# A transformer block's adaLN units placed anew, its modulation in two halves, and every engine's order laid anew

### What is the reference?

```python
D_MODEL, SEQ, CTX_LEN, FFN_HIDDEN = 1024, 1024, 256, 2816
...
        ada = jax.nn.silu(c) @ w_ada[l] + b_ada[l]
        ada_c = jax.nn.silu(c_ctx) @ w_ada[l] + b_ada[l]
        sh1, sc1, gt1, sh2, sc2, gt2 = jnp.split(ada[:, None, :], 6, axis=-1)
        h = modulate(rmsnorm(x, g_pre_mix[l]), sh1, sc1)
        hc = modulate(rmsnorm(ctx, g_pre_mix[l]), sh1c, sc1c)
        q, k, v, gq, gk, gv, gg, zf, zb = split_columns(h @ w_in[l])
...
        attn_lat = window_attention(q_h, k_h, v_h, kc_h, vc_h, attn_sink[l])
...
        gla_lat = gla_output(o_f + flip(o_b), gg, g_gla_norm[l])
        y = jnp.concatenate([attn_lat, gla_lat], axis=-1) @ w_out[l]
        x = x + gt1 * rmsnorm(y, g_post_mix[l])
        f = swiglu(modulate(rmsnorm(x, g_pre_ffn[l]), sh2, sc2), w_ffn_in[l], w_ffn_out[l])
        x = x + gt2 * rmsnorm(f, g_post_ffn[l])
```

### What was edited?

The eight early units get eight places of their own (the attention's and the GLA's memory, not yet in use, among them), so that no load waits for another unit to be used. They are computed in the order 0, 4, 1, 5, 2, 6, 3, 7, shift and scale in turn, and turned into two banks. The modulation's factors are made in two halves (`mod`), the exact projection waits for the second half of the tokens only in its middle, and the keep-warm ahead of the first projection stands behind the last turn. AdaLN units 22 and 23 go behind the far states and among the output projection; the wait for the last unit moves from `post_mix` to `out`. Two output weights go into the token buffers, and FFN loads may start once their token buffers are free. The keep-warm runs go from 14 to 4 and 6 to 4 rounds. Every engine has a written-out order, and the order of loads is new.

```diff
+ADA_ORDER = [u + w * (ADA_FIRST // 2) for u in range(ADA_FIRST // 2) for w in range(2)]
...
-KEEP_WARM = {"start": 15, "first norm": 6, "mixed": 14, "second norm": 6}
...
-    placed = []
-
-    def put(stage, tasks):
-
-        at = WHEN[stage]
-        first, distance = at if isinstance(at, tuple) else (at, 1)
-        placed.extend((first + distance * n, task) for n, task in enumerate(tasks))
-
-    put("ada first", [("ada", u) for u in range(ADA_FIRST)])
-    put("ada turn", [("ada turn", u) for u in range(ADA_FIRST)])
-    put("square first", [("square", s) for s in NEAR[:3]])
-    put("stat first", [("stat", s) for s in NEAR[:3]])
-    put("warm", [("keep warm", "first norm")])
...
+KEEP_WARM = {"start": 15, "first norm": 6, "mixed": 4, "second norm": 4}
...
+PE_STEPS = [
+    ("keep warm", "start"), ("gates stack",), ("ada", 0), ("ada turn", 0), ("ada", 4), ("ada turn", 4), ("stat", 1), ("h", 1), ("ada", 1),
+    ("stat", 0), ("ada", 5), ("ada", 2), ("ada turn", 1), ("h", 0), ("ada turn", 5), ("ada turn", 2), ("ada", 6), ("ada", 3), ("ada turn", 6),
+    ("stat", 2), ("ada", 7), ("ada turn", 3), ("ada turn", 7), ("keep warm", "first norm"), ("proj", "q0", 1), ("proj", "kv", 1), ("proj", "kv", 0),
+    ("stat", 3), ("proj", "kv", 2), ("stat", 4), ("ada", 8), ("proj", "q1", 1), ("ada row", 8), ("ada", 9), ("proj", "kv", 3), ("ada row", 9),
+    ("h", 2), ("proj", "kv", 4), ("proj", "gkz", 1), ("ada", 10), ("split", "kv"), ("proj", "gkz", 0), ("ada row", 10), ("ada", 11),
...
+    ("state", 6, 1), ("own values", 3), ("state", 7, 1), ("ada", 22), ("inter", 0), ("state", 8, 1), ("ada", 23), ("state", 9, 1), ("wo", 0),
+    ("ada row", 22), ("mix turn", 1), ("inter", 1), ("wo", 2), ("mix turn", 2), ("wo", 1), ("split", "wo1"), ("split", "wo2"), ("wo", 3),
+    ("keep warm", "mixed"), ("ada row", 23), ("h2 turn",), ("keep warm", "second norm"), ("f in", 0, 0), ("h", 8), ("f in", 0, 1), ("f in", 1, 0),
+    ("f turn", 0), ("h", 9), ("f in", 1, 1), ("f down", 0), ("f turn", 1), ("f in", 2, 0), ("f in", 2, 1), ("f down", 1), ("f turn", 2),
...
+ACT_STEPS = [
+    ("square", 1), ("ada", 0), ("ada", 4), ("stat", 1), ("square", 0), ("ada", 1), ("gates stack",), ("ada", 5), ("ada", 2), ("stat", 0),
+    ("square", 2), ("ada", 6), ("ada", 3), ("ada load first", 0), ("ada", 7), ("stat", 2), ("h", 1), ("h hi", 1), ("ada load first", 1), ("h", 0),
+    ("split", "kv"), ("h hi", 0), ("proj", "q0", 1), ("square", 3), ("h", 2), ("h hi", 2), ("proj", "kv", 1), ("square", 4), ("proj", "kv", 0),
...
+DVE_STEPS = [
+    ("gates stack",), ("stat", 1), ("stat", 0), ("mod", 0), ("h", 1), ("h", 0), ("mod", 1), ("stat", 2), ("h", 2), ("h lo", 1), ("split low", "kv"),
+    ("h lo", 0), ("square", 3), ("h lo", 2), ("square", 4), ("stat", 3), ("h", 3), ("stat", 4), ("ada", 8), ("h", 4), ("h lo", 3), ("ada", 9),
+    ("h lo", 4), ("ada row", 8), ("split low", "gkz"), ("ada row", 9), ("ada", 10), ("ada", 11), ("k split", 1), ("ada row", 10), ("k split", 0),
...
-    ("constant", "cols"), ("ada", 2), ("ada", 0), ("ada", 1), ("constant", "sink"), ("constant", "identity"),
-    ("x", OWN), ("x", PREV), ("constant", "gates2"), ("x", NEXT), ("ada", 3), ("ada", 4),
-    ("constant", "gain"), ("ada", 5), ("ada", 6), ("ada", 7), ("unit", "kv"), ("constant", "bias"),
-    ("unit", "q0"), ("x", CTX0), ("constant", "consts"), ("constant", "post mix"), ("x", CTX1), ("constant", "rope"),
...
+    ("constant", "sink"), ("constant", "identity"), ("constant", "gates2"), ("constant", "cols"), ("ada", 4), ("x", 1), ("x", 0), ("ada", 0),
+    ("ada", 6), ("ada", 1), ("ada", 5), ("x", 2), ("ada", 2), ("ada", 3), ("ada", 7), ("constant", "rope"), ("unit", "q0"), ("unit", "kv"),
+    ("constant", "gain"), ("x", 3), ("x", 4), ("constant", "bias"), ("unit", "q1"), ("constant", "post mix"), ("unit", "gkz"), ("constant", "consts"),
+    ("unit", "gq"), ("unit", "gv0"), ("unit", "gg0"), ("unit", "gv1"), ("unit", "gkz far"), ("x", 5), ("x", 6), ("x", 7), ("x", 8), ("unit", "gg1"),
+    ("x", 9), ("unit", "gv0 far"), ("unit", "gv1 far"), ("constant", "post ffn"), ("constant", "x own"), ("unit", "wo0"), ("unit", "wo1"),
...
+    F_AT = [n * FPIECE for n in [1, 4, 0, 2, 3] + list(range(5, F_RAWS))]
...
-        if n >= 5:
-            memory, at = (ada_rounded if memory is arena_r else ada_plain), (n - 5) * KT * NARROW
-        else:
-            at = base + n * RW
+        at = F_AT[n - 2] if n >= 5 else base + n * RW
...
-    ADA_PLACE = {u: (("ada", 0), ("ada", 1), ("w", RAW[1]), ("w", HIGH[1]))[u % 4] for u in range(ADA_FIRST)}
+    ADA_PLACE = dict(zip(ADA_ORDER, [("ada", 0), ("ada", 1), ("att", 0), ("att", 1), ("att", 2), ("gla", 0), ("w", RAW[1]), ("w", HIGH[1])]))
     ADA_PLACE.update({u: ("ada", u % 2) for u in range(ADA_FIRST, ADA)})
...
-    ada_ps = flat[:, 7 * 512:7 * 512 + 32]
+    ada_ps = [ps[:, bank, 0:16] for bank in (7, 4)]
...
+    def tokens_free(n):
+
+        buffers = [(F_AT[n] // FPIECE * 2 + m) % 5 for m in range(2)]
+        return projected.sem, projected.at([p for p in PROJ if BUFFER[p[1]] in buffers and p[0] not in EXACT][-1])
...
             elif UNIT_PLACE[u] in LATE:
-                sp.wait_ge(*ada_done(ADA - 1))
+                sp.wait_ge(*tokens_free(UNIT_PLACE[u] - 2))
...
+            elif n + 2 in LATE:
+                sp.wait_ge(*unit_done([u for u in UNITS if n + 2 in (UNIT_PLACE[u], UNIT_HIGH.get(u))][-1]))
             elif n < F_TOKENS:
-
-                sp.wait_ge(projected.sem, projected.at(LAST_PROJ))
+                sp.wait_ge(*tokens_free(n))
...
+            m = ADA_ORDER.index(u)
+            if m == 0:
                 pe.wait_ge(con_in.sem, 16)
+            if m == ADA_FIRST // 2:
+                pe.wait_ge(gates_ready.sem, 1)
             pe.wait_ge(ada_rows.sem, ada_rows.at(("ada", u)))
             for n in range(2):
-                c = 2 * (2 * u + n)
-                mm = pe.matmul(ada_ps[:, c:c + 2], acc[:, u % 2, n * P:(n + 1) * P], con[:, C_SEL:C_SEL + 2], start=True, stop=True)
+                c = 2 * (2 * (u % 2) + u // 4 * 4 + n)
+                mm = pe.matmul(ada_ps[m // 4][:, c:c + 2], acc[:, m % 2, n * P:(n + 1) * P], con[:, C_SEL:C_SEL + 2], start=True, stop=True)
             mm.then_inc(ada_turned.sem, 1)
 
         def stat(s):
...
             if u in EXACT:
                 pe.wait_ge(h_first.sem, h_first.at(("h", s)))
-                pe.wait_ge(h_second.sem, h_second.at(("h", s)))
                 pe.wait_ge(*unit_in(u))
                 for k in range(KT):
+                    if k == KT // 2:
+                        pe.wait_ge(h_second.sem, h_second.at(("h", s)))
                     mm = pe.matmul(ps[:, p % 2, 0:n], h_own[:, k, :], place(UNIT_PLACE[u], n, arena)[:, k, :], start=(k == 0), stop=(k == KT - 1))
...
-            act.wait_ge(mod_ready.sem, 1)
+            act.wait_ge(mod_ready.sem, 2)
...
-        def mod():
-
-            dve.wait_ge(ada_turned.sem, ada_turned.last)
-            own.made(dve.tensor_tensor(B1[:, :, :], ada_ps.rearrange("p (n w) -> p n w", w=2),
-                                       cols[:, 32:48].unsqueeze(2).broadcast_to([P, 16, 2]), ALU.add))
+        def mod(half):
+            k = slice(4 * half, 4 * half + 4)
+            dve.wait_ge(ada_turned.sem, 4 * (half + 1))
+            own.made(dve.tensor_tensor(B1[:, :, :].rearrange("p (m k) w -> p m k w", m=2)[:, :, k, :],
+                                       ada_ps[half].rearrange("p (m k w) -> p m k w", m=2, w=2),
+                                       cols[:, 32:48].rearrange("p (m k) -> p m k", m=2)[:, :, k].unsqueeze(3).broadcast_to([P, 2, 4, 2]), ALU.add))
             own.wait()
-            dve.scalar_tensor_tensor(A1[:, :, :], B1[:, 8:16, :], 1.0, cols[:, 16:24].unsqueeze(2).broadcast_to([P, 8, 2]),
+            dve.scalar_tensor_tensor(A1[:, k, :], B1[:, 8 + 4 * half:12 + 4 * half, :], 1.0, cols[:, 16 + 4 * half:20 + 4 * half].unsqueeze(2).broadcast_to([P, 4, 2]),
                                      ALU.add, ALU.mult).then_inc(mod_ready.sem, 1)
-            dve.wait_ge(mod_ready.sem, 1)
+            dve.wait_ge(mod_ready.sem, half + 1)
 
...
-            dve.wait_ge(ada_kept.sem, ada_kept.last)
+            dve.wait_ge(ada_kept.sem, ada_kept.at(("ada", ADA_FIRST + D // NARROW - 1)))
...
         def out():
+            dve.wait_ge(ada_kept.sem, ada_kept.last)
...
```

More of the change, by code:

```diff
@@ L770, in steps_of @@
+STEPS = PE_STEPS
 def steps_of(engine):
-    def at(placed):
-        kind = placed[1][0]
-        return placed[0] + WHEN.get(f"{engine} {GROUP.get(kind, kind)}", 0) + MOVED.get((engine, *placed[1]), 0)
-    return [task for _, task in sorted(PLACED, key=at)]
+    return {"ACT": ACT_STEPS, "DVE": DVE_STEPS, "POOL": POOL_STEPS}[engine]
 RING = [tuple(s[1:]) if s[0] == "proj" else s for s in STEPS if s[0] == "proj" or (s[0] == "ada" and s[1] >= ADA_FIRST)]
@@ L842, in program @@
     F_TOKENS = base // FPIECE
-    assert F_AT[-1] + FPIECE <= ARENA
+    assert max(F_AT) + FPIECE <= ARENA
     def carve(name, sizes):
```

(34 more changed lines are left out.)

461 lines of the change are left out of this document (79 added, 382 removed), and 19 rows, old and new, of tables (ACT_STEPS, DVE_STEPS, PE_STEPS).

### What does the profiler show before the change?

How to read it: one execution, slowest core, us unless ns; L and a number is a source line. 1 busy time by engine, 2 the same in 40 slices (tenths; PEclk the granted TensorE clock), 3 DMA queues, 4 the chain that set the end, 5 groups by cost and what they waited for, 6 DMA issues and landing times.

```text
span 393.9 us, 6461 instructions; the slowest of 8 cores (389.8 to 393.9 us)
## 1 busy us (share of the span) xinstructions
PE 364.7 (93%) x2546; PEld 303.7 (77%) x2546; DVE 231.6 (59%) x351; ACT 208.5 (53%) x353; POOL 32.9 (8%) x86
## 2 busy tenths in 40 slices
PE   8399697999999999998899899997999999999993
PEld 6167496699888988887788678985888888888872
DVE  0005677642323245798867377436749888788873
ACT  2123576423473233777784532324588777677562
POOL 1000002971100000000113100000000000000000
PEclk9759989699999999999899999998999999999999
DMA  7999999963683236668700502219899999999501
GB/s 186 313 347 305 294 296 275 291 223 116 250 270 108 106 108 221 209 226 290 247 0 2 213 2 76 88 41 310 328 327 334 343 340 349 341 339 349 227 0 53
DMA packets 13625, 86.13 MB, mean 219 GB/s; under 512 B 1907, under 2 KB 2171, under 8 KB 4124
## 3 DMA queue, kind: packets, MB, share of 16 engines
q1 hardware_dynamic: 11284, 68.95, 53.1%
q10 hardware_dynamic: 2312, 16.78, 12.3%
HBM read 85.20 MB, written 0.52 MB: 218 GB/s over the span
## 4 chain that ended last, share of the span: by engine, by line
PE 89%; DMA 3%; DVE 3%; issue 2%; ACT 1%; SPq 0%; DVEq 0%; ACTq 0%
PE ps L1287 27%; PE ps L1516 16%; PE ps L1543 8%; PE ps L1208 6%; PE ps L1277 4%; DMA ada_mem<-in_w_ada 3%; PE ps L1490 3%; PE ps L1201 3%; PE ps L1337 2%; PE ps L1259 2%; PE ps L1234 1%; PE ps L1402 1%; PE ps L1330 1%; PE ps L1250 1%; PE ps L1451 1%
## 5 line engine op out<-in xcount | busy, mean ns | idle before, releaser
L1287 PE MATMUL ps<-arena_r 128*128 128x256 f32 (+1 forms) x840 | 113.6, 293 | 0.0
L1287 PEld LDWEIGHTS ps<-arena_r 128*128 128x128 f32 x840 | 108.0, 194 | 3.6 <-issue 2.9
L2171 DVE TENSOR_TENSOR arena_r<-arena,att_r 128x2048 fp32r<-128x2048 f32 x17 | 38.6, 2284 | 2.3 <-ACT att_r L1807 2.3
L2171 DVE TENSOR_TENSOR arena_r<-arena,ada_mem_r 128x2048 fp32r<-128x2048 f32 x16 | 36.1, 2284 | 1.4 <-ACT ada_mem_r L1807 1.4
L1858 DVE TENSOR_TENSOR arena<-arena,rms 128x1024 f32<-128x1024 f32 x10 | 12.2, 1223 | 40.5 <-ACT rms L1625 40.5
L1516 PE MATMUL ps<-arena_r,gla_mem_r 128*128 128x512 f32 x88 | 34.7, 395 | 0.0
L1807 ACT ACTIVATE att_r<-arena 128x2048 fp32r<-128x2048 f32 x17 | 32.4, 1913 | 3.2 <-PE ps L1543 2.3
L1807 ACT ACTIVATE ada_mem_r<-arena 128x2048 fp32r<-128x2048 f32 x16 | 30.5, 1911 | 2.4 <-PE ps L1543 2.4
L1516 PE MATMUL ps<-ada_mem_r,gla_mem_r 128*128 128x512 f32 x88 | 28.2, 402 | 0.0
L1516 PE MATMUL ps<-att_r,gla_mem_r 128*128 128x512 f32 x88 | 28.1, 400 | 0.0
L1208 PE MATMUL ps<-ada_mem,scol 128*32 128x256 f32 x320 | 23.1, 410 | 5.3 <-DMA ada_mem<-in_w_ada 5.3
(11 more groups left out here) (235 smaller groups left out, 592.4 us busy)
## 6 DMA issues: line engine op xcount, KB each, us to landing
arena<-in_w_ffn_in SPq DMA_DIRECT2D x22, 1024.0 KB, 12.5
ada_mem<-in_w_ada ACTq DMA_DIRECT2D x16, 1024.0 KB, 6.5
arena<-in_w_ffn_out SPq DMA_DIRECT2D x11, 1024.0 KB, 12.6
arena<-in_x_slots SPq DMA_DIRECT2D x10, 512.0 KB, 9.4
arena<-in_w_ada SPq DMA_DIRECT2D x4, 1024.0 KB, 7.3
ada_mem<-in_w_ada SPq DMA_DIRECT2D x4, 1024.0 KB, 12.9
arena<-in_w_gv SPq DMA_DIRECT2D x4, 1024.0 KB, 8.8
arena<-in_w_wo SPq DMA_DIRECT2D x3, 1024.0 KB, 6.2
```

The source lines that it names most:

```text
L1287: mm = pe.matmul(ps[:, p % 2, 0:n], x[:, b, k, :], w[:, k, :], start=(m == 0), stop=(m == 3 * KT - 1))
L2171: dve.tensor_tensor(f_low[F_PLACE[unit]], f_raw[F_PLACE[unit]], f_high[F_HIGH[unit]].bitcast(F32), ALU.subtract).then_inc(f_lo.sem, 1)
```

### What were the times without the change?

| what | value |
|---|---|
| time, median of 3 runs | 404.36 us (403.2 to 405.21) |
| span of the profiled execution, slowest core | 393.9 us |
| spans of the 8 cores | 389.8 to 393.9 us |
| TensorE busy | 364.7 us, 93% of the span |
| VectorE / ScalarE / GpSimd busy | 231.6 / 208.5 / 32.9 us |
| TensorE's share of the chain that ended last | 89% |
| HBM read | 85.20 MB, 218 GB/s over the span |

### Did it help?

The edit saved 3.1% of the run time.

The changed kernel takes 391.28 us (389.86 to 393.27, 4 runs) against 404.78 us (403.20 to 406.36, 4 runs): ratio 0.969, 95% interval 0.965 to 0.972. That is 13.5 us, where the two profiled spans differ by only 5.1 (393.9 and 388.8 us). The page after, and the clock rows of core 4 in both kernels late in the FFN, show why.

What follows compares the result with a forecast made beforehand. TensorE was taken to set the time, busy 364.7 of 393.9 us. Gains and losses, 4.0 - 0.5 + 1 + 1.5 + 0.5 - 1 = 5.5 us, less 0.5 for new waits, gave 5 us: 399.3 us, range 394.5 to 403.5.

Steps and rivals of the forecast that it cites:

- 4.0 us earlier: At the start: the first exact projection begins at 44.0 us instead of 48.02, a gain of 4.0 us.
- the 0.5 to be given back: Behind the first projection: key/value projection follows closely, its inputs one 1 us operation later; 0.5 us of the gain lost.
- may shrink by 1 us: Between 60 and 80 us: a new order may cut TensorE's 2.7 us of idle time by 1 us.
- I count 1.5 us: At 260 to 280 us: two late adaLN units of 1 us each fill part of 3.4 us idle, gaining 1.5 us.
- +0.5 and -1: Behind the output projection: keep-warm cuts give about 0.2 and 0.3 us; lost granted clock costs 1 us.
- The charge of 1 us for the clock: Behind the output projection: with less keep-warm, idle TensorE may lose granted clock, charged at 1 us.
- Less 0.5 for new waits: Over the whole kernel: 0.5 us taken off the summed gain of 5.5 us for new waits.
- the two allowances of 0.5: The 0.5 us given back at the key/value projection and the 0.5 us taken off the sum for new waits.

### Why was the prediction wrong?

I forecast 399.3 us, 5 us less, with 394.5 to 403.5 as the range. It is 391.28 us, 13.5 us less. The direction held; the sum was too small by more than half, and the time lies outside the range.

**The main cause.** TensorE does the same work with fewer waits and less half clock behind them, because the new orders of VectorE and ScalarE put long preparations for later behind the short operation that TensorE waits for, and it runs fewer keep-warm matmuls. Up to the FFN, idle time fell by 4.0 us, keep-warm by 4.4 and time at half clock by 6.9 us (worth 3.4), 11.8 of the 12.3 us by which the FFN begins earlier (277.4 instead of 289.7, median of the cores). One place is shown cleanly: from the second exact projection to the next key/value projection TensorE took 10.7 us before, on every core, and 5.1 after, on every core, 1.1 of the difference being an adaLN unit that moved; with the split of the next weight put back ahead of the context tokens it took 8.8 again, and the kernel 4.2 us more. Four parts put back together (the start, this split, the two late units with their loads, the keep-warm) took 10.0 of 12.5 us away on one chip (406.42 against 396.44, before 408.91). That is not a clean share: by the stages the kernel with all four back is 2.7 us slower than the kernel before in two of them and 4.3 faster in two others.

**The start, "4.0 us earlier", less 0.5.** The first projection was forecast at 44.0 and came at 43.9. That part held in size, and its reason only in part: with the halves, the keep-warm and the exact wait put back, it came at 45.9, not at 47.9. The other 2 us came from VectorE no longer making the low part of the key/value weight (2.36 us) ahead of the tokens, which stood in the trace right between the modulation and the tokens. The step that failed is the 0.5 to be given back. The low part now comes behind the tokens, and the key/value projection waits 0.9 to 3.6 us for it. At the second exact projection, with one adaLN unit of 1.1 us more ahead of it, 0.3 us of the 4.0 was left (61.9 against 62.2), and the kernel with the start put back had 62.1. In time it had a ratio of 0.970 to the kernel before, the changed one 0.969.

**The stretch from 60 to 80 us, "may shrink by 1 us".** This step failed in its size. The part around the adaLN row (two matmuls that finish an adaLN unit), from the second exact projection to the next key/value projection, shrank by 5.6 us (10.7 to 5.1), 4.5 without the moved unit. I took a part of the 2.7 us of idle as the price and left out the clock beside it in the same row, 0.83: TensorE had 7.6 us at half clock between the first projection and the first near gv0 projection, in the median, and has 1.7 after. The wait was there because VectorE and ScalarE split the next weight (2.6 and 2.2 us) ahead of the context tokens and the adaLN row. With that order back, TensorE waited 0.7 to 4.9 us at the row (0 to 1.1 in the changed kernel). The start and this stretch together were forecast at 4.5 us and gave 6.3 (first near gv0 projection at 104.0 instead of 110.3 us).

**The middle, "I count 1.5 us".** This is the largest error. From the first near gv0 projection to the turn behind the output projection the trace is 7.0 us shorter (2.2 + 4.8). I counted only the idle time that two 1 us units could fill. Up to the far gv0 projections, 1.4 us of idle time went and one unit more left than came in. In the rear I counted 1.5 of the 3.4 us of idle time as filled. But 2.41 of these were one wait for the GLA's output, on every core, with half clock behind it on seven of eight, and all of it is gone; it is gone too with all four parts back (67.7 us against 70.3). The new place of the GLA's own products and of the FFN's first splits is the likely reason, but no run shows it alone. The units' own share is open. With them and their loads back where they had been among the far projections, the kernel took 401.1 us on a chip where the kernel before took 407.0 (ratio 0.987 instead of 0.969), and the FFN began 6.0 us later, but in part through a wait longer than that of the kernel before: a load of 1 MB goes out ahead of a slot of tokens. With the loads alone back, the slot came into use 5.5 to 8.0 us after its issue, not 4.5 to 4.9, and TensorE waited up to 2.85 us for it. In the kernel before that load is issued behind the slot, and TensorE waited 0.95 us.

**Keep-warm and clock, +0.5 and -1.** That the chain of the norm, not the keep-warm, ends last held for the changed kernel: behind the shorter keep-warm and the last adaLN row TensorE idles 2.83 us, and the turn behind runs at half clock on seven cores, 3.50 us instead of 2.04. It would not have held with the old keep-warm, and that failed in the sum. The chain itself had become shorter, some 5.1 us instead of 5.9 from the end of the output projection, and the old 28 matmuls would have ended last: with 28 and 12 matmuls back the stage up to the turn was 1.7 us longer and the next 0.8 shorter. So the cut gave 0.9 us net, where I had a loss of 0.5. The charge of 1 us for the clock was about right here, but it had the wrong sign for the kernel as a whole.

**"Less 0.5 for new waits".** The new orders did make one, the 0.9 to 3.6 us for the low part of the key/value weight above; it is the price of the start and more than the two allowances of 0.5 together.

**What the traces alone would have hidden.** The spans of the two profiled executions differ by 5.1 us, just what I forecast. That is a chance of the clock: the profiled execution before ran its FFN at the full clock in 96.0 us, the one after partly at 0.81 in 102.5, while the timed runs of the kernel before that list their clock have 0.92 to 0.93 in the mean, not 0.96.

### What carries over to other kernels?

Where TensorE waits, price the row with its granted clock, not with the idle time alone: waits of 2.4 to 4.9 us were followed here by 3.4 or 6.8 us at half clock on most cores, and on some by none. Work without an early deadline, and above all its loads, belongs in the stretch where the busiest engine waits and the DMA engines are free; in an engine that keeps its order, a long preparation for later is put behind the short operation that another engine waits for now. Follow an earlier start to the next few edges before it is counted: here 4.0 us at the first projection were 0.3 at the fifth. An edit that puts a part back into the changed kernel can make a wait that the kernel before never had, so compare its waits with both kernels. Compare stage edges across all cores, and look at the clock of the last stage before two spans are subtracted.

### What did the runs show of the hardware that was not expected?

- A third level of TensorE's clock, 0.81 of full speed, beside full and half. It fills 45 to 98 us of the FFN in every profiled execution but one, on both chips of the experiments too, and makes the FFN 101 to 107 us long instead of 96.0. The Trainium skill, "TensorE: Matmul & The Clock Gate" (Part 1), names such a level, 13/16 of the clock, as a limit that a whole die shares under dense matmuls; the trace agrees in the level (13/16 is 0.8125). It does not hold it throughout: on the second chip cores 0 to 3 had it for 95 us in one piece and cores 4 to 7 in three pieces of 15.1 us with full clock between, and the execution of the kernel before at 1.00 through its whole FFN shows that it isn't always there.
- The same wait has not the same clock behind it: behind the output projection TensorE idled 2.83 us on all eight cores of the changed kernel, and the turn then took 3.4 to 3.6 us on the cores with a full record of it, but 2.05 on core 7.
- The wait of one core is not that of another: with the late units and their loads back, TensorE waited 4.6 us near 180 us on core 0 and less than 0.5 on core 1 in one execution, and the slowest core sets the time.
